# Norming and turning the latent columns within the projection, and computing latent queries and keys transposed

## What was changed

`latent` follows `project` without a barrier. ScalarE takes the sums of squares and roots after projection piece 1, VectorE norms the columns after its last low part, and TensorE turns them between pieces 3 and 4 (banks 4 and 5). The turned columns lie in another buffer. The unrotated query and key parts are computed with the weights as the stationary operand, which gives them transposed; the rotated query parts and the values stay token by token. The rotation reads PSUM directly. In outline, TensorE first, then ScalarE, then VectorE:

```diff
+        latent_columns = nc.alloc_sbuf_tensor_at("latent_columns", [P, 3 * T], F32, offset=hh_addr)
+                                                         ("latent", "project"),
-        cqT = wide_flat[:, 0:3 * T].rearrange("p (k t) -> p k t", t=T)
+        cqT = latent_columns[:, :].rearrange("p (k t) -> p k t", t=T)
...
+                    if name == "odd" and j == 3:
+                        turn_latents()
+            def turn_latents():
+                pe.wait_ge(lat_dve, 1)
+                for t in range(TT):
+                    for i in range(2):
+                        pe.transpose(psum[:, 4, i * T + t * P:i * T + (t + 1) * P],
+                                     big_n(O_CQ, 256)[:, t, i * P:(i + 1) * P], ident)
+                    last = pe.transpose(psum[:, 5, t * P:(t + 1) * P], big_n(O_CKV, P)[:, t, :], ident)
+                last.then_inc(lat_pe, 1)
...
             def latent(s, k):
-                pe.wait_ge(lat_dve, 1)
...
                 pe.wait_ge(lat_dve, 2)
                 n = PIECE0[s]
                 piece_in(n)
                 w = slot(n, (2, 768))
+                heads = w.rearrange("p i (h w) -> p i h w", h=MH)
                 for t in range(TT):
-                    for lo, hi in ((0, 512), (512, 768)):
-                        for i in range(2):
-                            last = mm(psum[:, 2 + 2 * t + lo // 512, 0:hi - lo], cqT[:, i, t * P:(t + 1) * P],
-                                      w[:, i, lo:hi], i == 0, i == 1)
-                used(last, n)
+                    for i in range(2):
+                        last = mm(psum[:, 4, t * T:(t + 1) * T], cqT[:, i, t * P:(t + 1) * P],
+                                  heads[:, i, :, P:P + 64], i == 0, i == 1)
+                last.then_inc(lat_pe, 1)
+                pe.wait_ge(proj_read, PROJ_AT["odd"] + 4)
+                for h in range(MH):
+                    for i in range(2):
+                        last = mm(psum[:, 2 + h // 2, h % 2 * T:(h % 2 + 1) * T], heads[:, i, h, 0:P], cqT[:, i, :],
+                                  i == 0, i == 1)
+                last.then_inc(lat_pe, 1)
                 piece_in(n + 1)
-                w = slot(n + 1, (1, 1024))
+                heads = slot(n + 1, (1, 1024)).rearrange("p o (h w) -> p (o h) w", h=MH)
+                for h in range(MH):
+                    last = mm(psum[:, 6 + h // 2, h % 2 * T:(h % 2 + 1) * T], heads[:, h, 0:P], cqT[:, 2, :], True, True)
+                last.then_inc(lat_pe, 1)
+                pe.wait_ge(proj_read, PROJ_AT["odd"] + 5)
                 for t in range(TT):
-                    for half in range(2):
-                        last = mm(psum[:, (6, 0)[t] + half, :], cqT[:, 2, t * P:(t + 1) * P],
-                                  w[:, 0, half * 512:(half + 1) * 512], True, True)
-                used(last, n + 1)
-                pe.wait_ge(lat_act, 3)
+                    last = mm(psum[:, t, :], cqT[:, 2, t * P:(t + 1) * P], heads[:, :, P:2 * P], True, True)
+                last.then_inc(lat_pe, 1)
+                pe.wait_ge(lat_pe, 5)
+                pe.nop().then_inc(piece_used, 2)
+                pe.nop().then_inc(split, 2)
+                pe.wait_ge(lat_act, 2)
+                for t in range(TT):
+                    pe.transpose(psum[0:64, 2, t * P:(t + 1) * P], big_n(O_KR, 64)[:, t, :], ident)
                 pe.wait_ge(lat_dve, 3)
                 for h in range(MH):
                     for t in range(TT):
                         at = (h % 2) * T + t * P
-                        pe.transpose(psum[:, 2 + h // 2, at:at + P], qm[:, t, h, 0:P], ident)
-                        pe.transpose(psum[:, 4 + h // 2, at:at + P], vmla[:, t, h, 0:P], ident)
-                        last = pe.transpose(psum[0:64, 6 + h // 2, at:at + P], qm[:, t, h, P:P + 64], ident)
...
+                        last = pe.transpose(psum[0:64, 4 + h // 2, at:at + P], qm[:, t, h, P:P + 64], ident)
                 last.then_inc(lat_pe, 1)
...
+                    if name == "odd" and j == 1:
+                        latent_roots()
...
             def latent(s, k):
...
+                act.wait_ge(lat_pe, 3)
+                act.activation(big[:, O_QNT:O_QNT + 1024], psum[:, 2:4, :].rearrange("p b w -> p (b w)"), ACT.Copy)\
+                    .then_inc(lat_act, 1)
+                act.wait_ge(lat_pe, 4)
+                act.activation(big[:, O_KNT:O_KNT + 1024], psum[:, 6:8, :].rearrange("p b w -> p (b w)"), ACT.Copy)
+                act.wait_ge(lat_pe, 5)
+                act.activation(vmla[:, 0, :, P:2 * P], psum[:, 0, :].rearrange("p (h w) -> p h w", h=MH), ACT.Copy)
...
+                if name == "odd":
+                    latent_columns_turned()
...
+            def latent(s, k):
+                dve.wait_ge(lat_pe, 2)
...
+                    ins = rope(qm[:, t, :, P:P + 64],
+                               psum[:, 4, t * T:(t + 1) * T].rearrange("p (h w) -> p h w", h=MH), t, tmp)
                 ins.then_inc(lat_dve, 1)
-                dve.wait_ge(lat_pe, 2)
...
+                dve.wait_ge(lat_pe, 5)
+                dve.tensor_copy(vmla[:, 1, :, P:2 * P], psum[:, 1, :].rearrange("p (h w) -> p h w", h=MH))
+                dve.wait_ge(lat_pe, 6)
+                dve.tensor_copy(aux[0:64, A_QRT:A_QRT + 1024], psum[0:64, 4:6, :].rearrange("p b w -> p (b w)"))
+                dve.tensor_copy(aux[0:64, A_KRT:A_KRT + T], psum[0:64, 2, 0:T])
```

More of the change, by code:

```diff
@@ L1313, in latent @@
             def latent(s, k):
-                pe.wait_ge(lat_dve, 1)
-                for t in range(TT):
-                    for i in range(2):
[L1317 to L1320, removed]
                 pe.wait_ge(lat_dve, 2)
@@ L1324, in latent @@
                 w = slot(n, (2, 768))
+                heads = w.rearrange("p i (h w) -> p i h w", h=MH)
                 for t in range(TT):
-                    for lo, hi in ((0, 512), (512, 768)):
-                        for i in range(2):
-                            last = mm(psum[:, 2 + 2 * t + lo // 512, 0:hi - lo], cqT[:, i, t * P:(t + 1) * P],
-                                      w[:, i, lo:hi], i == 0, i == 1)
-                used(last, n)
-                piece_in(n + 1)
-                w = slot(n + 1, (1, 1024))
-                for t in range(TT):
-                    for half in range(2):
-                        last = mm(psum[:, (6, 0)[t] + half, :], cqT[:, 2, t * P:(t + 1) * P],
-                                  w[:, 0, half * 512:(half + 1) * 512], True, True)
-                used(last, n + 1)
-                pe.wait_ge(lat_act, 3)
+                    for i in range(2):
[8 more added lines that the diff above has]
+                last.then_inc(lat_pe, 1)
+                piece_in(n + 1)
+                heads = slot(n + 1, (1, 1024)).rearrange("p o (h w) -> p (o h) w", h=MH)
[3 more added lines that the diff above has]
+                pe.wait_ge(proj_read, PROJ_AT["odd"] + 5)
+                for t in range(TT):
+                    last = mm(psum[:, t, :], cqT[:, 2, t * P:(t + 1) * P], heads[:, :, P:2 * P], True, True)
[6 more added lines that the diff above has]
+                    pe.transpose(psum[0:64, 2, t * P:(t + 1) * P], big_n(O_KR, 64)[:, t, :], ident)
                 pe.wait_ge(lat_dve, 3)
@@ L1342, in latent @@
                         at = (h % 2) * T + t * P
-                        pe.transpose(psum[:, 2 + h // 2, at:at + P], qm[:, t, h, 0:P], ident)
-                        pe.transpose(psum[:, 4 + h // 2, at:at + P], vmla[:, t, h, 0:P], ident)
-                        last = pe.transpose(psum[0:64, 6 + h // 2, at:at + P], qm[:, t, h, P:P + 64], ident)
-                for t in range(TT):
-                    last = pe.transpose(psum[0:64, 0, t * P:(t + 1) * P], big_n(O_KR, 64)[:, t, :], ident)
+                        last = pe.transpose(psum[0:64, 4 + h // 2, at:at + P], qm[:, t, h, P:P + 64], ident)
                 last.then_inc(lat_pe, 1)
@@ L1759, in project, with latent_roots @@
                         gates(j)
+                    if name == "odd" and j == 1:
+                        latent_roots()
+            def latent_roots():
+                act.wait_ge(proj_read, PROJ_AT["odd"] + 2)
+                for t in range(TT):
+                    act.activation(nrm[:, t, 0:256], big_n(O_CQ, 256)[:, t, :], ACT.Square,
+                                   accum_out=stat[:, t:t + 1])
+                    last = act.activation(nrm[:, t, 256:384], big_n(O_CKV, P)[:, t, :], ACT.Square,
+                                          accum_out=stat[:, 2 + t:3 + t])
+                link(last)
+                root_mean(stat[:, 0:2], 256)
+                root_mean(stat[:, 2:4], P).then_inc(lat_act, 1)
             def gates(j):
@@ L2470, in compressed, with rope @@
                     link(tt(o, o, part, ALU.add))
-            def rope(x_, t, tmp):
+            def rope(to, x_, t, tmp):
                 heads = x_.shape[1] if len(x_.shape) == 3 else 0
@@ L2478, in rope @@
```

(30 more changed lines are left out.)

## The program it belongs to

```python
def odd_mixer(h, w_in, w_out, q_norm, kv_norm, w_q_up, w_kv_up, sinks, rel_table):
    c_q, c_kv, k_rope, q_d, k_d, v_d = split_cols(h @ w_in, ODD_WIDTHS)
    o_c = mla_attention(c_q, c_kv, k_rope, q_norm, kv_norm, w_q_up, w_kv_up)
    o_d = swa_sink_attention(q_d, k_d, v_d, sinks, rel_table)
    return jnp.concatenate([o_c, o_d.astype(o_c.dtype)], axis=-1) @ w_out

def mla_attention(c_q, c_kv, k_rope, q_norm, kv_norm, w_q_up, w_kv_up):
    ...
    q = (rmsnorm(c_q, q_norm) @ w_q_up).reshape(B, S, H, MLA_NOPE + MLA_ROPE)
    kv = (rmsnorm(c_kv, kv_norm) @ w_kv_up).reshape(B, S, H, MLA_NOPE + MLA_V)
    q_rope = apply_rope(q[..., MLA_NOPE:], cos[:, None, :], sin[:, None, :])
    k_rope = apply_rope(k_rope, cos, sin)
    ...
        s = (jnp.einsum('bhqd,bhkd->bhqk', qn, k_nope)
             + jnp.einsum('bhqd,bkd->bhqk', qr, k_rope)).astype(jnp.float32) * scale
```

## The kernel as it stood

| what | us |
|---|---|
| median of three runs | 2391.02 |
| the profiled execution, its own time | 2391.78 |
| its span in the trace | 2390.0 |
| PE busy | 2129.0 (89% of the span) |
| DVE busy | 1592.3 (67%) |
| ACT busy | 981.7 (41%) |
| PE share of the chain that ended last | 75% |

### One profiled run, no edit

How to read it: one execution, slowest core, us unless ns; L and a number is a source line. 1 busy time by engine, 2 the same in 40 slices (tenths; PEclk the granted TensorE clock), 3 DMA queues, 4 the chain that set the end, 5 groups by cost and what they waited for, 6 DMA issues and landing times.

```text
span 2390.0 us, 30782 instructions
## 1 busy us (share of the span) xinstructions
PE 2129.0 (89%) x13094; PEld 1835.5 (77%) x13094; DVE 1592.3 (67%) x1307; ACT 981.7 (41%) x1072; POOL 709.9 (30%) x353
## 2 busy tenths in 40 slices
PE   7997978998999897899898869899898877999897
PEld 6896967998999896899796748677677566777675
DVE  5898436999899575799834565555464346555655
ACT  4433455334433454433333334434442334443443
POOL 2899101996899000499600000000000000000000
PEclk9998988999999897999899879999998788999998
DMA  9786614786786561678652036787884104867865
GB/s 331 261 271 211 203 54 152 263 273 229 256 272 225 160 182 45 228 259 274 205 156 99 1 140 235 278 298 253 287 283 156 36 9 167 288 241 284 304 241 190
DMA packets 281912, 495.95 MB, mean 208 GB/s; under 512 B 11816, under 2 KB 167576, under 8 KB 281616
## 3 DMA queue, kind: packets, MB, share of 16 engines
q1 hardware_dynamic: 257952, 410.20, 50.9%
q0 software_dynamic: 23552, 82.75, 10.1%
q10 hardware_dynamic: 272, 1.05, 0.1%
HBM read 486.57 MB, written 12.10 MB: 209 GB/s over the span
## 4 chain that ended last, share of the span: by engine, by line
PE 75%; DVE 12%; DMA 6%; ACT 4%; issue 2%; DVEq 0%; ACTq 0%; SPq 0%
PE psum L936 73%; DVE low L1933 3%; DVE nrm L1933 2%; DMA ring<-in_moe_w_up 2%; ACT wh L1585 2%; DMA ring<-in_ffn_w_up 2%; DMA ring<-in_moe_w_down 1%; PE psum L996 1%; DVE hl L1933 1%; PE psum L1152 1%; DMA ring<-in_moe_w_gate 1%; DVE hh L2062 1%; DVE xl L1933 0%; DVE aux L1933 0%; DVE nrm L1999 0%
## 5 line engine op out<-in xcount | busy, mean ns | idle before, releaser
L1933 DVE TENSOR_TENSOR low<-ring,wh 128x2048 fp32r<-128x2048 f32 (+2 forms) x338 | 969.6, 2892 | 417.4 <-ACT wh L1585 417.2
L1585 ACT ACTIVATE wh<-ring 128x2048 fp32r<-128x2048 f32 (+2 forms) x338 | 641.7, 1905 | 707.8 <-PE psum L936 279.2
L936 PE MATMUL psum<-xh,wh 128*128 128x256 f32 x1832 | 519.6, 284 | 7.9 <-DVE xl L1933 4.1
L936 PE MATMUL psum<-xl,wh 128*128 128x256 f32 x1832 | 518.9, 283 | 0.0
L936 PE MATMUL psum<-xh,low 128*128 128x256 f32 x1832 | 516.6, 282 | 0.0
L726 POOL TENSOR_TENSOR big<-big 128x1024 f32<-128x1024 f32 x144 | 376.6, 2615 | 11.3
L936 PEld LDWEIGHTS psum<-xh,wh 128*128 128x128 f32 x1832 | 351.0, 192 | 13.4 <-issue 7.4
L936 PEld LDWEIGHTS psum<-xl,wh 128*128 128x128 f32 x1832 | 349.1, 191 | 1.5
L936 PEld LDWEIGHTS psum<-xh,low 128*128 128x128 f32 x1832 | 349.5, 191 | 0.0
L936 PE MATMUL psum<-wh,xh 128*128 128x256 f32 (+5 forms) x864 | 277.8, 322 | 12.6 <-DVEq L629 5.9
L936 PE MATMUL psum<-wh,xl 128*128 128x256 f32 (+5 forms) x864 | 276.5, 320 | 0.0
(11 more groups left out here) (330 smaller groups left out, 2488.5 us busy)
## 6 DMA issues: line engine op xcount, KB each, us to landing
ring<-in_moe_w_gate SPq DMA_DIRECT2D x64, 1024.0 KB, 5.5
ring<-in_moe_w_up SPq DMA_DIRECT2D x64, 1024.0 KB, 5.6
ring<-in_moe_w_down SPq DMA_DIRECT2D x64, 1024.0 KB, 5.9
big<-in_ada_w POOLq DMA_DIRECT2D x48, 1024.0 KB, 8.0
ring<-in_ffn_w_gate SPq DMA_DIRECT2D x44, 1024.0 KB, 5.5
ring<-in_ffn_w_up SPq DMA_DIRECT2D x44, 1024.0 KB, 5.6
ring<-in_ffn_w_down SPq DMA_DIRECT2D x44, 1024.0 KB, 6.3
ring<-in_mlstm_w_in SPq DMA_DIRECT2D x16, 1024.0 KB, 5.6
```

Source lines behind the costliest of these rows:

```text
L936: return pe.matmul(out_, lhsT, rhs, start=start, stop=stop, **kw)
L1585: act.activation(wh[n % PARTS][:, 0:w], ring[n % RING][:, 0:w], ACT.Copy).then_inc(high, 1)
L1933: return dve.tensor_tensor(out_, a, b, op)
```

## Measured

New time over old: 0.994, so faster.

The kernel after the change took 2373.36 us (median of 20 runs, 2362.29 to 2382.96), the one before 2389.01 us (20 runs, 2377.92 to 2397.64), so 15.65 us less: a ratio of 0.994, 95% interval 0.9926 to 0.9953, which is 11.2 to 17.7 us. The profiled execution's span is 2374.1 us.

The account below looks back on a forecast made before the run. The prediction took the serial chain between odd projection and attention as the bound: 0.7 + 9.2 + 1.2 + 1.8 = 12.9 us against 27.1, so 14.2 us less, perhaps a microsecond more from attention; 2376 us, range 2366 to 2382.

Parts of the forecast that it names:

- the path's sum: From the odd projection's end to its attention: 0.7 + 9.2 + 1.2 + 1.8 = 12.9 us against 27.1, 14.2 us less.
- the stretch of 27.1 us holds this one chain and nothing else beside it: Between TensorE leaving the odd projection (1855.54 us) and the first attention product (1882.67 us), nothing else runs beside the chain.
- the first 7.8 us go behind the projection and only six turns of 0.7 us remain: Latent norms and turns move behind projection pieces 2 to 4; TensorE keeps six turns at 0.12 us each, 0.7 us.
- the products run at the full clock, 9.2 us in place of 12.1: Latent products: with no idle ahead, all 5120 columns run at 1.8 ns a column, 9.2 us instead of 12.1.
- the copy of 1.95 us ahead of the turns leaves the path, and ten turns stay: After the latent products: queries and keys come out turned, copied during later products; ten turns remain, 1.2 us.
- About 1.8 us of copies out: Last copies after the ten turns, before the first attention product: about 1.8 us on the path.
- the attention may keep a higher clock for a while after the shorter gap: Attention behind the changed stretch: a possible higher clock for a while, worth a microsecond or so.
- what stands behind follows in series and passes the gain on: Attention, output projection and experts follow the changed stretch in series and pass on its 14.2 us gain.
- The way to the other side: Small products fall to half clock, about 9 us; projection piece 4 comes 6 us late; about 2392 us; slower: chance 0.02.

## Review

### Why the prediction was right, and what it mis-sized

The main cause of the measured 15.65 us is that the serial norms and turns of the latent columns left the path, and with them a barrier and the half clock that followed TensorE's wait: 10.19 us of the 14.62 us by which the path from the projection's last product to the attention's first got shorter. That path fell from 27.13 to 12.51 us (11.86 and the six turns that now stand in the projection), 14.62 us less. With that move alone the path was 16.94 us, 10.19 us less; with the transposed products alone it was 23.08 us, 4.05 us less. The two parts nearly add up (14.24 us). The forecast of 2376 us was 15 us under the median of the first three runs before the change, 2391.02 us; the 20 runs give 15.65 us, 11.2 to 17.7 us by the interval. The terms of the path's sum fit its 14.62 us one by one; that the two totals lie within 1 us of each other is closer than the runs can show.

- That the stretch of 27.1 us holds this one chain and nothing else beside it was too strong: VectorE rotated the keys beside the first products (1863.2 to 1864.7 us). None of that was on the chain, so the sum does not suffer.
- That the first 7.8 us go behind the projection and only six turns of 0.7 us remain: right in the sum. The first 1.2 us of them (1855.54 to 1856.75 us) were not norms and turns, though, but ScalarE's copies of the projection's last piece and the barrier behind it. The six turns took 0.65 us, and the squares, norms and copies ran while TensorE worked through the other projection pieces.
- That the products run at the full clock, 9.2 us in place of 12.1: right, 8.9 us at a granted clock of 1.00. That the clock is a cause of its own was shown by filling TensorE's wait in the kernel before with products of no use: the first 16 latent products then took 5.44 us in place of 8.41, and the path was 3.63 us shorter. So of the 10.19 us of the move, some 3.6 are the clock that no longer falls, 1.5 the barrier (put back into the changed kernel it made the stretch behind the projection 13.37 us in place of 11.86), and the other 5.1, by subtraction, are the norms themselves. This split takes the clock and the barrier from one execution each and assumes that the parts add up. The Trainium skill, page "TensorE: Matmul & The Clock Gate", section "What's actually happening", says that the throttled state is the default and activity releases it; the filled wait agrees, with 1.00 where the unfilled one was followed by 0.65.
- That the copy of 1.95 us ahead of the turns leaves the path, and ten turns stay: right. The ten turns took 1.27 us, after 0.3 us of issue that the sum had left out; with the move alone the copy of 1.95 us and all 26 turns were back, and the path was 4.43 us longer than with both parts.
- About 1.8 us of copies out: right, 1.65 us from the last turn to the first attention product.
- That the attention may keep a higher clock for a while after the shorter gap, worth a microsecond or so: mis-sized, it gave nothing. The first 21.5 us of the attention had a granted clock of 0.60 before and after, after gaps of 2.0 and 1.65 us on TensorE. After the change the first 1.3 us of it ran at 1.00, and then it ran at 0.50 until 1882.5 us.
- That what stands behind follows in series and passes the gain on: right in sign. Behind the change the two traces differ by 2.2 us, ahead of it by 3.5 us, in stages where nothing was edited, so a single pair of traces shows the gain only in the stretch, and the medians over 20 runs show that it arrives.
- The way to the other side, half clock in the sparser products and a late projection piece, did not occur: the products had 1.00, and VectorE had finished the last piece's low part at 1836.8 us, about 7.6 us before TensorE began that piece. From the copy of the projection's turned input to the copy of its last piece it took 46.9 us after the change against 46.3 us before, and 0.65 us of that are the six turns.

What stays open: with the transposed products alone the median fell by 9.1 us (ratio 0.9959, interval 0.9944 to 0.9974, which is 6.2 to 13.4 us) though the path lost only 4.05 us. The one trace puts most of the surplus ahead of the change: the projection's turned input came 6.3 us earlier, and a stretch of the first block alone was 4.6 us shorter, at a granted clock of 0.89 in place of 0.85. Whether that is what moved the median was not tried. With the move alone the median fell by 7.8 us (interval 5.0 to 13.4 us), which the path's 10.19 us fits.

### What to carry to other kernels

Where a short serial chain of small operations (squares, root, norm, turn) stands between two dense stretches of TensorE, look in the dense stretch ahead for idle time of the other engines and issue the chain there, as soon as its inputs exist; only its TensorE part stays on the path. Count the clock with it: here a wait of 7.8 us in which TensorE was busy for 1.5 us was followed by products at a granted clock of 0.65, while the 1.3 us of idle at a barrier left it at 1.00, so look at the granted clock behind each wait. When a product's result is turned afterwards, swapping which operand is stationary gives it turned, in this kernel at the same count of columns (5120), and takes off the path both the turns and the copy that feeds them.

### What was unexpected of the hardware

The granted clock of the attention's first part did not follow TensorE's busy time. By the profile TensorE was busy for all of 21.5 us there, and the clock was 0.60 on average, so mostly at the lower of its two levels of 1.2 and 2.4 GHz (after the change it was 0.50 from 1865.73 to 1882.50 us, with TensorE busy throughout); in one execution of the changed kernel with the barrier between the projection and the latent stage put back, the same products behind the same gap of 1.65 us ran at 0.90 and took 16.5 us. In the Trainium skill, page "TensorE: Matmul & The Clock Gate", section "What's actually happening", activity releases the throttle; in this stretch of five traces TensorE was busy and the lower clock stayed for most of it, and the measurement decides. Why the sixth trace differs is not shown. Equal products elsewhere in the program also met different clocks from one profiled execution to another (150.4 us at 0.85 and 145.8 us at 0.89 for the same 939 products). That is 4.6 us, and the whole times of one kernel scatter by some 20 us, so the traces were compared stretch by stretch.
